# Layer 1's modulation moved to VectorE, and the fifth FFN 0 tile's weights read from a bf16 copy

### What does this kernel compute?

```python
c_act = jax.nn.silu(c)
for i in range(DEPTH):                        # DEPTH = 2
    mod = c_act @ ada_w[i] + ada_b[i]         # 1024 -> 6144
    sh_m, sc_m, g_m, sh_f, sc_f, g_f = jnp.split(mod, N_ADA, axis=-1)
    h = modulate(rms_norm(x, norm_gains[i, 0]), sh_m, sc_m)
    # i = 0: gated short convolution; i = 1: chunked attention (own chunk + 8 before, 16 heads)
    h = mixer(h)
    x = x + g_m[:, None, :] * rms_norm(h, norm_gains[i, 1])
    h = modulate(rms_norm(x, norm_gains[i, 2]), sh_f, sc_f)
    h = swiglu(h, ffn_w_gate_up[i], ffn_w_down[i])      # D_FF = 2816
    x = x + g_f[:, None, :] * rms_norm(h, norm_gains[i, 3])
```

### Which lines change?

Layer 1's modulation leaves TensorE. Its weights are stored transposed in f32; SyncE loads them in 48 blocks of 128x1024 (512 KB each) into the x buffer that the 24 units used, one after the other, and VectorE multiplies each block with a row of c and sums along the row. The blocks stand at eight places among the gate/up steps and four among the down steps of each of four ffn0 tiles. The row of c is made once, in the first convolution tile. The 17 ffn0 weight units, resident in their slots, are copied to `wbf` by SyncE during ffn0 tiles 1 to 3, and the fifth tile reads them from there. Of the 25 casts that fill `wbf` with layer 1's weights, 20 now stand in layer 0's FFN (14 before), and 5 in the first attention tile (11 before, over the first two).

```diff
-LATE_AT = ((8, 13, 16, 19), (2, 7, 12, 17), (2, 7, 12, 17), (2, 7, 12, 17))
-LATE = 17
+MOD_AT = (1, 4, 7, 10, 12, 14, 17, 20)
...
-PARTS = (2, 4)
-ADA = [("ada", L, v, p) for L in range(2) for v in range(6) for p in range(PARTS[L])]
+PARTS = 2
+ADA = [("ada", 0, v, p) for v in range(6) for p in range(PARTS)]
+MOD = [("mod", v, c) for v in range(6) for c in range(KC)]
...
-STREAM = SECOND
+STREAM = SECOND + AGAIN
...
@@ ffn0_items
-    late = [("ada", 1, v, p) for v in range(6) for p in range(4)][6 * t:6 * t + 6]
+    late = MOD[12 * t:12 * t + 12]
     for j in range(JC):
         o += [("g", st, j), ("u", st, j)]
-        if j in LATE_AT[t]:
+        if j in MOD_AT:
             o.append(late.pop(0))
...
     for b in range(NB):
         o += [("tr", nxt, b), ("m2", st, 0, b, 0, JC)]
-        if b % 2 == 0:
-            o.append(late.pop(0))
+        o.append(late.pop(0))
         o += [("m2", st, 1, b, 0, JC)]
         o.append(("post", st, b))
...
@@ kq, TensorE
+            if item == ("k", 0, 0):
+                for name in AGAIN:
+                    w.wait_ge(self.w_bf[STREAM_AT[name]], name)
...
@@ ScalarE and VectorE, new
+        def crow():
+            w.wait_ge(self.crow_in, "row")
+            e.activation(out=self.tres_row, in_=self.G0[:], func=AF.Tanh, scale=0.5).then_inc(self.crow_tanh.sem, self.crow_tanh.add("row"))
...
+        def crow():
+            w.wait_ge(self.crow_tanh, "row")
+            e.scalar_tensor_tensor(out=self.c_row[:], in0=self.tres_row, scalar=1.0, in1=self.G0[:], op0=ALU.add, op1=ALU.mult).then_inc(
+                self.crow_done.sem, self.crow_done.add("row"))
+
+        def mod(item):
+
+            _, v, c = item
+            sub, c0 = v // 3, 136 + 8 * (v % 2)
+            raw = self.st(c0, KC)
...
+            w.wait_ge(self.mod_in, item)
+            e.tensor_tensor_reduce(out=self.x[NX - 1], in0=self.x[NX - 1], in1=self.c_row[:], scale=0.5, scalar=0.0, op0=ALU.mult, op1=ALU.add,
+                                   accum_out=self.st(c0 + c)).then_inc(self.mod_done.sem, self.mod_done.add(item))
+            if c < KC - 1:
+                return
...
@@ pool_program
-        late = [name for name in ADA if name[1] == 1]
+        beside = [item for item in ORDER if item[0] == "u" and item[1][0] == "ffn0" and item[1][1] < RESIDENT and item[2] in (2, 7, 12, 17)]
+        beside += [("m2", ("ffn0", t), 0, b) for t in range(RESIDENT) for b in (0, 2)]
...
         for i in range(len(SECOND)):
-            if i < 14:
-                at = late[i + 4]
-            elif i < 23:
-                at = ("S", 1, 24 + 4 * (i - 14))
+            if i < 20:
+                at = beside[i + 4]
             else:
-                at = ("S", 2, 8 * (i - 23))
+                at = ("S", 1, 16 + 8 * (i - 20))
...
@@ sp_program
+        def keep_w(name):
+            key = (name, None)
+            s = LOADS.slot[key]
+            nk, width = shape_of(name)
+            i = STREAM_AT[name]
+            w.wait_ge(self.w_cast[s], key)
+            e.dma_start(out=self.wbf[i, :, 0:nk * width], in_=self.slots[s][:, 0:nk * width]).then_inc(self.w_bf[i].sem, self.w_bf[i].add(name))
...
+        def load_mod(n):
+            if n:
+                w.wait_ge(self.mod_done, MOD[n - 1])
+            else:
+                self.block_free(w, BLOCKS.early[-1])
+            e.dma_start(out=self.x[NX - 1], in_=self.wmod[n]).then_inc(self.mod_in.sem, self.mod_in.add(MOD[n]))
...
+        for n in range(len(MOD)):
+            work.append((AT[MOD[n - 1]] if n else BLOCKS.free[BLOCKS.early[-1]], 4, n, load_mod, (n,)))
+        for i, name in enumerate(AGAIN):
+            work.append((AT[("u", ("ffn0", 1 + i // 6), 3 * (i % 6) + 1)], 4, i, keep_w, (name,)))
```

More of the change, by code:

```diff
@@ L56, in key_of @@
 def key_of(name, tile):
-    if name in STREAM_AT or name in AGAIN and tile == RESIDENT:
+    if name in SECOND or name in AGAIN and tile == RESIDENT:
         return name, tile
@@ L74, in shape_of @@
     if name[0] == "ada":
-        return KC, D // PARTS[name[1]]
+        return KC, D // PARTS
     return KC, 384 if name[0] == "cin" else 512
@@ L109, in conv_in_items @@
         o += [("cin", t, fc)] + more[fc]
+        if (t, fc) == (0, 3):
+            o.append(("crow",))
     return o
@@ L376, in __init__ @@
                 self.last[key] = i
-        free = [-1] * 18
-        held = [None] * 18
+        free = [-1] * 17
+        held = [None] * 17
         for key in self.key:
@@ L381, in __init__ @@
             if name[0] == "ada":
-                s = LATE if name[1] else min(range(HT1), key=lambda x: free[x])
+                s = min(range(HT1), key=lambda x: free[x])
             elif name[0] == "cin":
@@ L419, in __init__ @@
                 continue
-            late = AT[("g", ("ffn0", 0), 0)] < i < LOADS.last[(ADA[-1], None)]
+            late = AT[("g", ("ffn0", 0), 0)] < i < AT[MOD[-1]]
             s = min(range(NX - 1 if late else NX + 2 if i < AT[("g", ("ffn0", 0), 0)] else NX), key=lambda x: free[x])
@@ L424, in __init__ @@
             if s == NX - 1 and not late:
-                (self.early if i < LOADS.last[(ADA[-1], None)] else self.later).append(key)
+                (self.early if i < AT[MOD[-1]] else self.later).append(key)
             if self.before[key]:
@@ L611, in signals @@
         self.x_out = [c("x_out%d" % s, 16) for s in range(NX + 2)]
-        self.w_cast = [c("w_cast%d" % s, 16) for s in range(18)]
+        self.w_cast = [c("w_cast%d" % s, 16) for s in range(17)]
+        self.crow_in = c("crow_in", 16)
+        self.mod_in = c("mod_in", 16)
         self.w_load = [c("w_load%d" % s, 16) for s in range(RING)]
-        self.w_bf = [c("w_bf%d" % i, 16) for i in range(len(SECOND))]
+        self.w_bf = [c("w_bf%d" % i, 16) for i in range(len(STREAM))]
         self.bias_in = [c("bias_in%d" % i, 16) for i in range(NBIAS)]
@@ L619, in signals @@
         self.c_tanh = c("c_tanh")
+        self.crow_tanh = c("crow_tanh")
         self.sq_done = c("sq_done")
@@ L633, in signals @@
         self.c_done = c("c_done")
+        self.crow_done = c("crow_done")
+        self.mod_done = c("mod_done")
         self.hpre_done = c("hpre_done")
@@ L748, in unit @@
             s = LOADS.slot[key]
[L749 removed]
+            if key[1] is None:
                 w.wait_ge(self.w_cast[s], key)
@@ L760, in ada @@
             bank = bank_of(item, main)
-            for c in range(KC // PARTS[L]):
+            for c in range(KC // PARTS):
                 for kc in range(KC):
@@ L1074, in act_program @@
                 tr(item)
+            elif kind == "crow":
+                crow()
             elif kind == "cin":
@@ L1133, in turned @@
-            w.wait_ge(self.col_done, key)
+                w.wait_ge(self.ab_done, ("ada", 0, v - 1, PARTS - 1))
+            elif v > 1:
+                w.wait_ge(self.gcol_done, ("ada", 0, 2 if v > 3 else 5, PARTS - 1))
+            e.tensor_tensor(out=self.col[:, 0:n], in0=src, in1=bT, op=ALU.add).then_inc(self.col_done.sem, self.col_done.add(item))
+            w.wait_ge(self.col_done, item)
             if v % 3 == 2:
-                e.tensor_tensor(out=self.gcol[:, 2 * L + sub, n * p:n * p + n], in0=self.col[:, 0:n], in1=self.gT[:, L, 2 * sub + 1, n * p:n * p + n],
-                                op=ALU.mult).then_inc(self.gcol_done.sem, self.gcol_done.add(key))
+                e.tensor_tensor(out=self.gcol[:, sub, n * p:n * p + n], in0=self.col[:, 0:n], in1=self.gT[:, 0, 2 * sub + 1, n * p:n * p + n],
+                                op=ALU.mult).then_inc(self.gcol_done.sem, self.gcol_done.add(item))
@@ new lines, in crow @@
+        def crow():
[6 more added lines that the diff above has]
+            raw = self.st(c0, KC)
+            if c == 0:
+                w.wait_ge(self.crow_done, "row")
+            if c == 0 and v > 1:
+                w.wait_ge(self.gcol_done if (v - 2) % 3 == 2 else self.ab_done, ("mod", v - 2))
+            w.wait_ge(self.mod_in, item)
[3 more added lines that the diff above has]
+                return
+            w.wait_ge(self.mod_done, item)
+            bT = self.bT[:, 1, v * KC:v * KC + KC]
+            if v % 3 == 0:
+                e.tensor_tensor(out=self.AB[:, 1, sub, 1, :], in0=raw, in1=bT, op=ALU.add).then_inc(self.ab_done.sem, self.ab_done.add(("mod", v)))
+                return
+            e.tensor_tensor(out=raw, in0=raw, in1=bT, op=ALU.add).then_inc(self.col_done.sem, self.col_done.add(("mod", v)))
+            w.wait_ge(self.col_done, ("mod", v))
+            if v % 3 == 2:
+                e.tensor_tensor(out=self.gcol[:, 2 + sub, :], in0=raw, in1=self.gT[:, 1, 2 * sub + 1, :], op=ALU.mult).then_inc(
+                    self.gcol_done.sem, self.gcol_done.add(("mod", v)))
+                return
+            e.scalar_tensor_tensor(out=self.AB[:, 1, sub, 0, :], in0=raw, scalar=1.0, in1=self.gT[:, 1, 2 * sub, :], op0=ALU.add, op1=ALU.mult).then_inc(
+                self.ab_done.sem, self.ab_done.add(("mod", v)))
```

(26 more changed lines are left out.)

60 lines of the change are left out of this document (26 added, 34 removed).

### What did one profiled run look like?

The page is one execution under the profiler, slowest core; times in us unless marked ns, Lnnn a source line. Parts: engine busy times, 40 slices in busy tenths (PEclk is TensorE's granted clock), DMA queues, the critical chain, the costliest instruction groups (busy, mean ns, idle before and its releaser), DMA issues. The chain is left out here.

```text
span 1929.5 us, 30455 instructions; the slowest of 8 cores (1914.3 to 1929.5 us)
## 1 busy us (share of the span) xinstructions
PE 1821.8 (94%) x12152; PEld 924.6 (48%) x12152; DVE 981.3 (51%) x1908; ACT 797.5 (41%) x1551; POOL 236.2 (12%) x473
## 2 busy tenths in 40 slices
PE   2999999989999999999996699999999999999998
PEld 1454444434444444444553345555455554554443
DVE  0566666533333333322773436765577547885532
ACT  3444554322222223244553243655445535544311
POOL 2002112101111010011331210000200002000100
PEclk8999999999999999999998899999999999999999
DMA  9958999956667776359899989524675347532841
GB/s 184 186 146 175 226 209 190 213 113 142 115 136 139 125 152 197 88 202 175 148 172 184 130 269 263 170 105 150 238 242 177 135 154 258 186 137 102 292 172 62
DMA packets 85489, 330.85 MB, mean 171 GB/s; under 512 B 7650, under 2 KB 7778, under 8 KB 69476
## 3 DMA queue, kind: packets, MB, share of 16 engines
q1 hardware_dynamic: 53716, 235.05, 36.1%
q0 software_dynamic: 31632, 93.85, 32.5%
HBM read 384.97 MB, written 63.44 MB: 232 GB/s over the span
## 5 line engine op out<-in xcount | busy, mean ns | idle before, releaser
L802 PE MATMUL ps<-hT,slot 128*128 128x512 bf16 x4512 | 1018.4, 380 | 7.5 <-DMA slot<-wunits 6.9
L802 PEld LDWEIGHTS ps<-hT,slot 128*128 128x128 bf16 x4512 | 426.0, 98 | 496.2 <-issue 7.2
L835 PE MATMUL ps<-slot,act 128*128 128x512 bf16 x1840 | 414.9, 380 | 27.8 <-DMA slot<-wlater 22.6
L1047 ACT ACTIVATE P<-z,stats 128x640 bf16<-128x640 f32 x256 | 211.9, 828 | 315.8 <-DVE stats L1267 251.1
L835 PEld LDWEIGHTS ps<-slot,act 128*128 128x128 bf16 x1840 | 174.5, 98 | 227.4 <-DMA slot<-wlater 23.1
L1234 DVE TENSOR_TENSOR tres<-ps,G 128x512 f32<-128x512 f32 x144 | 99.6, 692 | 301.1 <-ACT junk L1019 244.8
L1029 ACT ACTIVATE th<-ps 128x512 f32<-128x512 f32 x198 | 116.5, 589 | 295.3 <-PE ps L802 295.3
L1187 DVE SCALAR_TENSOR_TENSOR th<-th,ps 128x512 f32<-128x512 f32 x198 | 135.8, 686 | 194.3 <-ACT th L1029 193.4
L1267 DVE CUSTOM_DVE_ANT_0 z<-ps,bias 128x640 f32<-128x640 f32 x256 | 209.1, 817 | 11.6 <-PE ps L875 7.5
L1019 ACT ACTIVATE junk<-ps 128x512 bf16<-128x512 f32 x144 | 85.8, 596 | 262.5 <-PE ps L835 260.1
L1275 DVE COPY PT<-ps 128x640 bf16<-128x640 bf16 x256 | 124.6, 487 | 107.5 <-PE ps L885 107.0
(11 more groups left out here) (81 smaller groups left out, 1197.9 us busy)
## 6 DMA issues: line engine op xcount, KB each, us to landing
slot<-wbf SPq DMA_DIRECT2D x96, 1024.0 KB, 7.2
x<-x SPq DMA_DIRECT2D x139, 512.0 KB, 6.1
slot<-wunits POOLq DMA_DIRECT2D x28, 1024.0 KB, 19.4
wbf<-wlater POOLq DMA_DIRECT2D x23, 1024.0 KB, 16.3
bias<-bias_t SPq DMA_DIRECT2D x64, 320.0 KB, 5.2
slot<-wlater POOLq DMA_DIRECT2D x16, 1024.0 KB, 29.5
x<-xa SPq DMA_DIRECT2D x28, 512.0 KB, 10.1
x<-wunits POOLq DMA_DIRECT2D x24, 512.0 KB, 7.8
```

What stands on the lines that cost most here:

```text
L802: ins = e.matmul(ps[:, bank, :], lhsT=W[:, kc, c0:c0 + 128], rhs=hT[:, kc, :], start=(kc == 0), stop=(kc == KC - 1))
L835: ins = e.matmul(ps[:, bank, :], lhsT=lhsT, rhs=W[:, j - j0, :], start=(j == 0), stop=(j == last - 1))
L1047: e.activation(out=self.P[:, i % 3, :], in_=self.z[:, i % 2, :], func=AF.Exp, bias=self.st(96 + i % 3), scale=-1.0, accum_out=self.st(104 ...
```

### How long did it take before?

| what | value |
|---|---|
| median of 3 runs | 1938.77 us (1935.09 to 1940.32) |
| the profiled execution's own time | 1931.25 us |
| span of its slowest core, the one shown | 1929.5 us (cores: 1914.3 to 1929.5) |
| busy over the span: TensorE, VectorE, ScalarE, GpSimd | 94%, 51%, 41%, 12% |
| casting transfers (q0) over the span | 93.85 MB, 32.5% of 16 engines' time |
| plain transfers (q1) over the span | 235.05 MB, 36.1% |
| 480 to 580 us (layer 0's FFN): TensorE, VectorE busy, DMA share | 100.00 of 100, 36.30, 0.68 |
| 1010 to 1060 us (attention, first tile): TensorE busy, clock, DMA share | 33.67 of 50, 0.90, 1.03 |
| 1060 to 1110 us: the same | 33.79 of 50, 0.83, 1.01 |
| TensorE's wait for a modulation unit's transfer (once, 300 to 440 us) | 7.1 us |
| its wait for a weight from `wbf` (once, 1110 to 1300 us) | 4.1 us |
| VectorE, one SCALAR_TENSOR_TENSOR of 128x512 f32 in SBUF | 748 ns |

### Faster or slower?

The kernel now needs 1.3% more time.

The changed kernel took 1963.39 us (median of 5) against 1938.77 us (median of 5 of the kernel before), a ratio of 1.0133 with a 95% interval of 1.0119 to 1.0148: 1.3% slower. The ratios leave out executions in which one die ran at a lower clock, which the medians contain, so a median and its ratio may differ a little; where only two executions are left, both times are given in place of a ratio.

What follows compares the result with a forecast made beforehand. TensorE, 94% busy, was taken as the bound. Gains of 30, 5, 4, 10 and 7.1 us (sum 56 us), less 5 us for the first load and 5 us for late ones, gave 1893 us, range 1876 to 1922.

Steps and rivals of the forecast that it cites:

- The gain in attention: First attention tile: plain bf16 reads and fewer casts would save 30 us idle, 5 us clock, 4 us later wait.
- the 30 us: First attention tile: the part of the 33 us of lost TensorE time that the prediction expected to win back.
- The modulation off TensorE: 24 modulation units leave TensorE, each delaying the next matmul 0.40 us: 10 us saved, plus their 7.1 us wait.
- The products on VectorE: Layer 0's FFN: 48 products of 128x1024, about 1.5 us each, 72 us in all, hidden with VectorE 36% busy.
- The DMA share: Layer 0's FFN, 440 to 840 us: q0 to about 35%, q1 to about 50%, 85% in all.
- the first load: Layer 0's FFN: the first modulation block, wanted at the FFN's second step, was charged 5 us.
- late ones: Layer 0's FFN: modulation loads landing late were charged 5 us in all.
- a limit of 8.3 us for each load: Layer 0's FFN: time for each 512 KB load into the one buffer, 9.8 - 1.5 us.
- a landing time of 4.6 us: x loads and stores in the kernel before, at 41.7% + 22.1% DMA share, landed in 4.6 us.
- The strongest way to the other side: FFN loads land in 12 us or more, VectorE waits: 648 against 470 us; half lost gives 1975 us; slower 0.09.

### Why was the prediction wrong?

The forecast was 1893 us, and the kernel took 1963.39 us. The main cause: the change puts 17 copies of weights to DRAM and six more casts into layer 0's FFN, where each of 48 modulation blocks must land in one buffer within about 8.3 us of the product before it. With the DMA engines at 84.2% in place of 63.8% the blocks landed in 9.1 us (median, 440 to 840 us), VectorE stood in order behind them for 191.7 us, and TensorE behind VectorE for 57.1 us and at a lower clock (0.89 at 720 to 840 us, 1.00 before). With 47 of the 48 loads left out, and all products, copies and casts kept, the kernel took 1892.16 us, a ratio of 0.9776 to the kernel before; with the 17 copies alone left out it took 1925.93 us, a ratio of 0.9957. It takes both halves: up to the start of attention, read as ScalarE's first copy of K, the whole change lost 60.9 us, the modulation without copies and casts 7.8 us, and the copies and casts with the modulation still on TensorE 44.9 us.

Point by point:

- The gain in attention, put at 39 us (30 of idle time, 5 of clock, 4 of a later wait). Right in kind, and too high: from the first copy of K to the end the kernel took 1068.1 us in place of 1097.7, a gain of 29.6 us. The 22.6 us wait for a cast weight and the 4.1 us wait for a streamed one went, and about 3 us are left, the clock among them. The term that was too high is the 30 us: it took in most of the 8.8 us for VectorE's copies of PT, and these stayed. In the same work of the first attention tile (1071 to 1171 us after, 1010 to 1110 before) TensorE waited for them 8.8 us again, and 14.2 us over the whole execution in both kernels; it was busy for 90.09 us of that stretch in place of 67.46.
- The modulation off TensorE, put at 10 us plus a wait of 7.1 us. This holds as far as it can be seen: with one modulation load in place of 48 attention started at 817.3 us in place of 831.8, 14.5 us sooner. The two terms were not measured apart.
- The products on VectorE, put at 1.5 us each and hidden. They took 1.22 us each, and were hidden: with all 48 of them and one load TensorE was busy for 130.00 of 130 us and 120.00 of 120 us in every stretch of the FFN.
- The DMA share, put at about 35% for the casting queue and about 50% for the plain one at 440 to 840 us. Measured: 34.6% and 49.6%. Partly this is luck: the stretched stage moved fewer bytes in that time (61.35 MB in the plain queue, where 69 were forecast), and each MB took more DMA time, 7.8 us cast and 3.2 us plain in place of the 6.7 and 3.0 reckoned with.
- The step that failed is the one that followed: "I charge 5 us for the first load, wanted at the second step of the FFN, and 5 us for late ones." Ahead of attention the kernel lost 60.9 us where the sum had a gain of 7 us. The prediction had a limit of 8.3 us for each load and a landing time of 4.6 us, and took the second from a stretch at 63.8%, though it had itself worked out 85% for after. At that share x blocks took 7.0 us and modulation blocks 9.1 us (medians), over the limit. The limit was also too simple: it is an average over uneven places, the closest of which leave 5.7 us, and landing times ran from 3.4 to 23.1 us. With 14 casts in this stage in place of 20 the blocks landed in 6.8 us (median), under 8.3, and VectorE still waited for them 155.6 us. A late block delays all that follow it, as there is one buffer and VectorE works in order: from the start of the first product to that of the last, 525.5 us went by (366.8 to 892.3), 11.2 us for each of 47 intervals; with one load in place of 48 it was 453.8 us (358.4 to 812.2), 9.7 us each, the FFN's own pace. The difference, 71.7 us, is nearly all of the 75.4 us by which attention started sooner there (817.3 against 892.7 us). As the products stand at fixed steps of the FFN, this says where the time was lost, and not how much of it was waiting and how much the lower clock.
- The first load, put at 5 us. VectorE waited 8.2 us for it, and it is the second that hurt more: issued 19.4 us late, behind the load of an x block that waited for a store, and waited for 24.0 us. With the first tile's products started at step 8 in place of step 1 the ratio was 1.0060 in place of 1.0133, some 14 us.
- The strongest way to the other side was named as it happened (late loads, VectorE waiting in order), and its time of 1975 us is near the 1963 us measured. The nearness is partly luck: it took landings of 12 us or more and 648 us for the 48 products, and then half of the loss without a reason for the half; the runs had 9.1 us (median) and 525.5 us. Its chance of 0.09 was low for a chain whose limit and load the prediction had put so close together.

The Trainium skill, DMA: Bandwidth & Descriptors, section Anatomy of one DMA — SWDGE (gpsimd) path, gives a DMA of the GpSimd path about 2.0 us plus its bytes over 436e3 per us; by it, as an estimate from that page, 512 KB on free engines would take 3.2 us. The fastest modulation load took 3.4 us, which is near, but it was issued by SyncE; on the page's own path the fastest casting load of 512 KB at 440 to 840 us of the kernel before took 5.1 us, with other transfers beside it. The median of 8.8 us over all 48 modulation loads shows how little such a figure says once other transfers are in the way. The same page, section Rules for kernel authors, says that transfers issued from different engines run on the same 16 DMA engines and interleave. The runs agree: casts issued by GpSimd delayed loads issued by SyncE, as putting six of them back into attention took VectorE's wait for those loads from 191.7 to 155.6 us.

How much is traffic and how much the order of waiting is settled only in part. With VectorE spared all waits for modulation blocks, but SyncE waiting for each to land, TensorE was busy for all of 350 to 600 us at a higher DMA share than the changed kernel's, so up to there the order of waiting is the cause. After that the time went elsewhere: the ratio was 1.0085, VectorE waited 95.8 us for x blocks, and TensorE 27.7 us for VectorE and 19.0 us for a copy to land. A second buffer for the blocks would be the clean test, and no run has one.

### What carries over to other kernels?

Work moved out of a full stage costs what it meets in the stage that takes it, and DMA time is to be budgeted like engine time. When a chain loads through one buffer, compare the landing times at the new DMA share, not the old one, with the intervals between uses, and take the slow landings and the shortest intervals, not only the middle ones: here a median landing of 6.8 us within an average of 8.3 us still cost 155.6 us of waiting. And compare a stage before and after by the same work, not by the same microseconds, once what stands ahead of it has moved. Last, an engine that waits in order for a side task's data stops its main task too, so a side task is better placed where a late block costs nothing.

### What did the runs show of the hardware?

- The same 512 KB modulation loads, from the same place in the kernel, landed in 5.3 us (median of all 48) at a DMA share of 62.2%, in 6.8 us at 72.4% and at 79.3%, and in 8.8 us at 84.2%. Casting loads of 512 KB for the same weights went from 7.8 us to 13.7 us when the share rose from 63.8% to 91.4% (440 to 840 us).
- The same 24 MB sent from DRAM to DRAM in place of DRAM to SBUF landed in 23.0 us per 512 KB (median of 47) and brought the share to 0.99 and 1.02, where the loads to SBUF had 0.89 and 0.87.
- Idle gaps cost twice, by the gap and by the clock after it. Four waits of VectorE, 10.0, 11.3, 17.2 and 12.5 us, follow one another in the last FFN stretch; at 765 to 830 us TensorE was busy for 40.99 of 65 us and the granted clock was 0.81. Over 350 to 900 us the matmuls of the gate and up steps took 393 ns on average, in place of the 379 ns each of an FFN without such gaps.
